# Adding tiles on VectorE before the products that make the means

### What does this kernel compute?

```python
def layernorm(x, g, b):
    xf = x.astype(jnp.float32)
    xc = xf - jnp.mean(xf, axis=-1, keepdims=True)
    var = jnp.mean(xc * xc, axis=-1, keepdims=True)
    return (xc * lax.rsqrt(var + EPS) * g.astype(jnp.float32) + b.astype(jnp.float32)).astype(x.dtype)
...
    a_out = jax.nn.silu(layernorm(cconv, conf_ln_g, conf_ln_b))
...
    y = y.reshape(bsz, L, D_INNER).astype(u.dtype) * jax.nn.silu(z)
    m_out = rmsnorm(y.reshape(bsz, L, N_SSM_GROUPS, D_INNER // N_SSM_GROUPS),
                    ssm_norm_g.reshape(N_SSM_GROUPS, D_INNER // N_SSM_GROUPS)).reshape(bsz, L, D_INNER)
    out = jnp.concatenate([a_out, m_out], axis=-1) @ w_out
```

### What was edited?

The three adds of `sum_tiles` turn 8 tiles into one (4 + 4, 2 + 2, 1 + 1), in the scratch tile that later holds the squares; one product then makes the mean. It is done once for the layer norm's sum, in VectorE's queue after it has taken item 3 and before a decode step, and once for the squares, in item 5 after the difference of item 6 and before the mask of item 5. On TensorE the first mean moves behind the projection that follows item 3. For groups 0 to 2 one add joins the two tiles of squares. A semaphore `tile_sums` takes the place of `ln_n`, whose part `ln_xc` takes over.

```diff
@@ -266,7 +266,7 @@
         ln_stat = sem("ln_stat")
         ln_xc = sem("ln_xc")
         ln_sq = sem("ln_sq")
-        ln_n = sem("ln_n")
+        tile_sums = sem("tile_sums")
         a_out_ready = sem("a_out_ready")
         dt_act = sem("dt_act")
         hrow_ready = sem("hrow_ready")
@@ -831,7 +831,7 @@
                     z0 = zs[:, 0:6, :]
                     a.activation(z0, z0, ACT.Silu)
                     for j in range(KD):
-                        act.wait_ge(ln_n, j // 2 + 1)
+                        act.wait_ge(ln_xc, j // 2 + 2)
                         a.activation(cat[:, j, :], cat[:, j, :], ACT.Silu, scale=par("ln_g", j), bias=par("ln_b", j))\
                             .then_inc(a_out_ready, 1)
                 if i in DECODE_ACT:
@@ -1082,22 +1082,23 @@
             project(NFIRST + 1)
             for i in range(2 * NG):
                 item(i)
-                if i == 3:
-                    pe.wait_ge(conv_done, KD - len(PE_CONV))
-                    pe.wait_ge(conv_s_done, 1)
-                    pe.wait_ge(proj_evac, POS["c", 7, 0] + 1)
-                    pe.wait_ge(btok_ready, 1)
-                    mean_of(cat, 7, mean_k).then_inc(ln_stat, 1)
                 if i == 5:
-                    pe.wait_ge(ln_sq, 1)
-                    mean_of(ln_sqr, 7, mean_k).then_inc(ln_stat, 1)
+                    pe.wait_ge(tile_sums, 2)
+                    mean_of(ln_sqr, 7, mean_k, n=1).then_inc(ln_stat, 1)
                 for n in AFTER_ITEM[i]:
                     project(n)
+                if i == 3:
+                    pe.wait_ge(btok_ready, 1)
+                    pe.wait_ge(tile_sums, 1)
+                    mean_of(ln_sqr, 7, mean_k, n=1).then_inc(ln_stat, 1)
 
             def group_mean(gr):
 
-                pe.wait_ge(gsq_ready, gr + 1)
-                mean_of(u, 3 + gr, mean_g, n0=2 * gr, n=2).then_inc(gstat, 1)
+                if gr < 3:
+                    pe.wait_ge(tile_sums, gr + 3)
+                else:
+                    pe.wait_ge(gsq_ready, gr + 1)
+                mean_of(u, 3 + gr, mean_g, n0=2 * gr, n=1 if gr < 3 else 2).then_inc(gstat, 1)
 
             def w_out_half(n, hf):
 
@@ -1564,12 +1565,21 @@
             dve.wait_ge(xbc_ready, NX // 2 + 1)
             v.tensor_tensor(dtx[:, :, :], xbc[:, 0:KD, NPR:T], chd[:, :, 0:8], ALU.mult).then_inc(dtx_ready, 1)
 
+            def sum_tiles(x):
+
+                link(v.tensor_tensor(ln_sqr[:, 0:4, :], x[:, 0:4, :], x[:, 4:8, :], ALU.add))
+                link(v.tensor_tensor(ln_sqr[:, 0:2, :], ln_sqr[:, 0:2, :], ln_sqr[:, 2:4, :], ALU.add))
+                v.tensor_tensor(ln_sqr[:, 0, :], ln_sqr[:, 0, :], ln_sqr[:, 1, :], ALU.add).then_inc(tile_sums, 1)
+
             difference(0)
             for i in range(2 * NG):
                 if i == NG:
                     dve.wait_ge(st_ready, NG)
                 if i + 1 < 2 * NG:
                     difference(i + 1)
+                if i == 5:
+                    dve.wait_ge(ln_sq, 1)
+                    sum_tiles(ln_sqr)
                 spread_done(i)
                 if i == NG:
                     dve.wait_ge(ln_stat, 1)
@@ -1579,7 +1589,7 @@
                     dve.wait_ge(g_root, 1)
                     for j in range(0, KD, 2):
                         v.tensor_tensor(cat[:, j:j + 2, :], cat[:, j:j + 2, :],
-                                        ps[:, 7, 0:T].unsqueeze(1).to_broadcast([P, 2, T]), ALU.mult).then_inc(ln_n, 1)
+                                        ps[:, 7, 0:T].unsqueeze(1).to_broadcast([P, 2, T]), ALU.mult).then_inc(ln_xc, 1)
                 take(i)
                 if i < 2:
                     scale_x(2 + i)
@@ -1587,6 +1597,11 @@
                     dve.wait_ge(out_ssm_p, 16)
                     dve.wait_ge(out_ssm_s, 16)
                     dve.wait_ge(out_conf, 32)
+                if i == 3:
+                    dve.wait_ge(conv_done, KD - len(PE_CONV))
+                    dve.wait_ge(conv_s_done, 1)
+                    dve.wait_ge(proj_evac, POS["c", 7, 0] + 1)
+                    sum_tiles(cat)
                 if i in DECODE_DVE:
                     decode(DECODE_DVE.index(i))
 
@@ -1595,6 +1610,11 @@
                 dve.wait_ge(y_s_ready, 2 * gr + 2)
                 v.tensor_tensor(cat[:, 8 + 2 * gr:10 + 2 * gr, :], cat[:, 8 + 2 * gr:10 + 2 * gr, :],
                                 zs[:, 2 * gr:2 * gr + 2, :], ALU.mult).then_inc(ycat_ready, 1)
+
+            def sum_squares(gr):
+
+                dve.wait_ge(gsq_ready, gr + 1)
+                v.tensor_tensor(u[:, 2 * gr, :], u[:, 2 * gr, :], u[:, 2 * gr + 1, :], ALU.add).then_inc(tile_sums, 1)
 
             def add_a(n):
 
@@ -1610,6 +1630,8 @@
             add_a(1)
             decode(5)
             gate_y(2)
+            sum_squares(0)
+            sum_squares(1)
             add_a(2)
             decode(6)
             add_a(3)
@@ -1617,6 +1639,7 @@
             decode(7)
             gate_y(3)
             add_a(5)
+            sum_squares(2)
             add_a(6)
             for gr in range(NG):
                 dve.wait_ge(g_root, gr + 2)
```

### What did one profiled run look like?

The page is one execution under the profiler, slowest core; times in us unless marked ns, Lnnn a source line. Parts: engine busy times, 40 slices in busy tenths (PEclk is TensorE's granted clock), DMA queues, the critical chain, the costliest instruction groups (busy, mean ns, idle before and its releaser), DMA issues.

```text
span 562.7 us, 7634 instructions
## 1 busy us (share of the span) xinstructions
PE 531.6 (94%) x2749; PEld 344.8 (61%) x2749; DVE 263.4 (47%) x791; ACT 162.6 (29%) x384; POOL 85.2 (15%) x103
## 2 busy tenths in 40 slices
PE   4999999998999999989898999999999999999993
PEld 3788888886767788878743343434343434444882
DVE  0799797645737664522640323232313131313653
ACT  3211311115367699232430101010101010203433
POOL 4000061713325206500000000000000000000000
PEclk9999999999999999999999999999999999999997
DMA  8833444487875578789989988999999999999001
GB/s 335 277 146 144 146 144 146 156 226 276 211 248 165 178 294 342 281 266 425 370 314 408 422 331 338 398 425 421 422 422 422 420 423 421 422 419 395 4 0 77
DMA packets 35692, 164.27 MB, mean 292 GB/s; under 512 B 5768, under 2 KB 12744, under 8 KB 19664
## 3 DMA queue, kind: packets, MB, share of 16 engines
q1 hardware_dynamic: 25200, 140.27, 64.2%
q0 software_dynamic: 5920, 21.27, 10.6%
q10 hardware_dynamic: 4544, 2.37, 1.6%
HBM read 155.06 MB, written 8.84 MB: 291 GB/s over the span
## 4 chain that ended last, share of the span: by engine, by line
PE 92%; DVE 4%; issue 1%; ACT 1%; POOL 1%; DVEq 0%; POOLq 0%; ACTq 0%
PE ps L1011 25%; PE ps L1273 20%; PE ps L1112 10%; PE ps L1303 10%; PE ps L1248 5%; PE ps L1336 5%; PE ps L960 2%; PE ps L1206 1%; PE ps L1175 1%; PE ps L1002 1%; PE ps L1200 1%; PE ps L978 1%; PE ps L1213 1%; PE ps L1037 1%; PE ps L1034 1%
## 5 line engine op out<-in xcount | busy, mean ns | idle before, releaser
L1011 PE MATMUL ps<-u,ring 128*128 128x264 f32 x640 | 143.9, 386 | 0.0
L1011 PEld LDWEIGHTS ps<-u,ring 128*128 128x128 f32 x640 | 121.4, 190 | 21.5 <-issue 0.8
L1273 PE MATMUL ps<-ring,xraw 128*64 128x512 f32 x464 | 102.8, 595 | 5.0 <-DVE glu L1783 4.9
L1273 PEld LDWEIGHTS ps<-ring,xraw 128*64 128x64 f32 x464 | 33.1, 137 | 63.3 <-issue 62.5
L1112 PE MATMUL ps<-cat,ring 128*128 128x264 f32 x256 | 58.0, 387 | 1.5 <-DVE cat L1624 1.5
L1303 PE MATMUL ps<-ring,xraw 128*64 128x512 f32 x256 | 58.5, 598 | 0.7 <-ACT xraw L923 0.7
L1112 PEld LDWEIGHTS ps<-cat,ring 128*128 128x128 f32 x256 | 48.4, 190 | 10.6 <-DVE cat L1624 1.9
L650 POOL DMA_INDIRECT xbc<-u_rows,slot_tok x8 | 7.6, 948 | 252.0 <-DVE slot_tok L1738 252.0
L1303 PEld LDWEIGHTS ps<-ring,xraw 128*64 128x64 f32 x256 | 16.9, 136 | 32.1 <-issue 28.8
L575 POOL TENSOR_TENSOR glu<-asg 128x256 f32<-128x256 f32 x8 | 21.4, 2669 | 96.1 <-ACT asg L722 96.1
L1783 DVE COPY glu<-ps 128x264 f32<-128x264 f32 x8 | 3.5, 432 | 68.2 <-PE ps L1313 68.2
(11 more groups left out here) (301 smaller groups left out, 617.9 us busy)
## 6 DMA issues: line engine op xcount, KB each, us to landing
ring<-in_w_moe SPq DMA_DIRECT2D x90, 1024.0 KB, 14.6
ring<-in_w_in SPq DMA_DIRECT2D x20, 1024.0 KB, 5.1
ring<-in_w_out SPq DMA_DIRECT2D x8, 1024.0 KB, 6.4
ring<-in_state_s POOLq DMA_DIRECT2D x8, 512.0 KB, 10.6
out_h_s_out<-ring POOLq DMA_DIRECT2D x8, 512.0 KB, 7.2
ring<-in_w_pleg SPq DMA_DIRECT2D x4, 1024.0 KB, 23.0
glu<-bc_rows POOLq DMA_DIRECT2D x4, 512.0 KB, 8.0
ring<-bc_rows POOLq DMA_DIRECT2D x4, 512.0 KB, 8.1
```

The source lines that it names most:

```text
L1011: ins = mm(ps[:, BANK[n], 0:T], wv[:, k, q * P:(q + 1) * P], u[:, k, :], start=(k == 0), stop=(k == KD - 1))
L1273: ins = mm(ps[e * CAP:(e + 1) * CAP, gu, :], xg[:, 4 * hf + k, e * CAP:(e + 1) * CAP], wk, start=(hf == 0 and k == 0), stop=(hf == 1 and k ...
```

### How fast was the old version?

| | before |
|---|---|
| time, median of 3 runs | 564.39 us (562.76 to 564.49) |
| the profiled execution's own span | 562.7 us |
| TensorE products (PE) | 531.6 us busy, 94%, 2749 instructions |
| VectorE (DVE) | 263.4 us busy, 47%, 791 |
| ScalarE (ACT) | 162.6 us busy, 29%, 384 |
| GpSimd (POOL) | 85.2 us busy, 15%, 103 |
| share of TensorE in the chain that ended last | 92% |
| share of VectorE in that chain | 4% |

### Faster or slower?

The edit cost 1.1% of the run time.

The changed kernel takes 570.71 us (median of 4 runs, 570.08 to 571.55) where the kernel before took 564.24 us beside it; the ratio is 1.0107 with a 95% interval of 1.0079 to 1.0136, about 6.0 us slower.

A forecast was written before the change was run, and what follows sets the result against it. The prediction took TensorE to bound the kernel, taking turns with VectorE between the scan's items. It summed 564.4 us + 2.0 us (late items) + 0.2 us (output product) to 566.6 us, range 563.8 to 568.8.

The forecast's parts named there:

- the 6.23 us of products saved there: Between the scan's items: the part of the 7.56 us for 17 tiles saved there; the other 1.33 us falls in the output product.
- One set of three adds takes 2.35 us: On VectorE: three adds estimated at 1.25 + 0.7 + 0.4 us, standing in its queue ahead of masks TensorE needs.
- Item 4 starts 0.7 us late, item 5 3.4 us, item 6 and all behind it 2.0 us: Between the scan's items: masks delayed by the adds make TensorE start these items late; 2.0 us enters the sum.
- The sum: Whole kernel: 564.4 us plus 2.0 us late from item 6 on plus 0.2 us in the output product, 566.6 us.
- In the output product the shorter group means give nothing or cost 0.2 us: Output product: three shorter means would give 1.33 us, but TensorE waits 1.5 us for the adds of groups 0 and 2.
- the 1.5 us: Output product: TensorE's estimated total wait for sums of groups 0 and 2, queued behind decode steps and gates of other groups.
- 563.8 us if the adds came early enough: Faster case: adds and squares come early, only the masks' 0.7 us stays and the group means return 1.33 us.
- 556.8 us if all waits were hidden: Extreme case for the whole kernel: no wait shows and the 7.56 us of removed products counts in full.
- 566.6 us, at most 568.8 us: Whole kernel time: predicted 566.6 us, range 563.8 to 568.8; chances faster 0.08, within 0.3% 0.42, slower 0.50.
- 1.6 us of slack ahead of item 4: Before item 4: masks were ready at 177.96 and TensorE came at 179.57 in the kernel before.

### Why was the prediction wrong?

**The main cause.** The changed kernel is 6.0 us slower because the layer norm adds stand in VectorE's queue ahead of the masks that TensorE needs for items 4 and 5 of the scan's eight. With the adds of the layer norm alone, and the group means as before, the kernel took 571.19 us against 564.47 us, the whole loss. Three things make up the 7.68 us by which the output product, the stage behind the items, starts late. The adds themselves: with the next two taken away (and the group means as before) it starts 2.41 us late and the kernel took 566.95 us, 1.0046 of the kernel before. A decode operation on VectorE meets an addition on GpSimd and waits for it: 2.46 us for one of 0.29 us, 2.19 us of the delay (4.60 us of delay with TensorE kept busy, less 2.41). And TensorE's clock: after a wait of 5.74 us it ran at 0.50 of full speed, and it fell again after a wait of 1.84 us; with products that nobody reads in those waits the clock stayed at 1.00 and the output product started 3.08 us earlier. The sizes of the last two depend on the order in which they are taken away: with the meeting alone avoided, by letting GpSimd's addition wait, the output product started 4.76 us earlier, which leaves 0.51 us to the clock (2.92 us late, less 2.41). With the meeting the clock took 3.08 us, or 1.54 where its second fall did not come (6.14 us late with the layer norm adds alone). So a part of what the clock cost was itself brought about by the meeting, which made the first wait 5.74 us long and not 3.58.

**Point by point.**

- *Between the items TensorE takes turns with VectorE, so the 6.23 us of products saved there are more than lost in waits.* Right. TensorE waited 9.7 us in three places for masks, against 0.3 us before.
- *One set of three adds takes 2.35 us.* Nearly: 2.62 us for the first (172.82 to 175.44) and 2.47 us for the squares (187.72 to 190.19).
- *Item 4 starts 0.7 us late, item 5 3.4 us, item 6 and all behind it 2.0 us.* This is the step that failed. As the price of the adds alone it was close: 0.86, 3.65 and 2.4 us with the side effects removed. In the changed kernel it was 3.03, 7.23, 6.02, and 7.68 us at the output product. The sum moved every VectorE operation behind the adds later at its old length and every TensorE product behind a wait at its old length; what the move would make them meet, and the clock, stood in it at nothing. The decode step that had run from 173.72 to 175.77, clear of GpSimd's addition at 177.40, was moved into it (2.46 us for its last operation instead of 0.29), and the products behind the long wait ran at half clock (4.82 us for a projection instead of 3.72).
- *In the output product the shorter group means give nothing or cost 0.2 us, since TensorE waits 1.5 us for the adds of groups 0 and 2, which queue behind decode steps.* In the changed kernel this stage gave 0.30 us, with a wait of 0.8 us for group 0's add and none for group 2's. The reason was right for group 0 only, and the 1.5 us was too small for that group: the wait was 2.24 us with the group adds alone, 2.23 us with GpSimd's addition held, and 2.24 us with TensorE kept busy, though the output product started 2.92 us and 4.60 us late in the last two. It did not shrink as TensorE came later, since the decode step ahead of the adds waits for ScalarE and GpSimd, whose work had moved with the items. In the changed kernel that decode step started 6.25 us later than with the group adds alone (81.30 against 75.05 us, counted from a product ahead of everything the change touches), but TensorE, held up once more by the half clock behind item 6, came 7.7 us late. That difference of 1.4 us is what made the wait 0.8 us. The group adds alone took 566.24 us against 563.73 us, a ratio of 1.0029 (0.9999 to 1.0058), with 1.69 us lost by the clock in that profile. This is also why the 3.1 us given back between the items with TensorE kept busy did not shorten the kernel (570.88 us): 1.4 us of it came back as a longer wait, and in that profile the products behind it ran at half clock.
- *563.8 us if the adds came early enough, 556.8 us if all waits were hidden.* They were not; no kernel with any of the adds had a lower median than the kernel before.
- *566.6 us, at most 568.8 us.* It was 570.71 us. The forecast of 2.2 us more than before lacked the two side effects, 2.19 and 3.08 us. The rest of the kernel took 1.09 us less than before in the profiled runs, with its last norm at full clock instead of half; that is luck as far as is known, and without it the miss would have been larger.

### What carries over to other kernels?

Work taken off the busiest engine and put into another engine's in-order queue is worth only what the slack of that queue allows at that place: here 1.6 us of slack ahead of item 4 and none ahead of item 5, against 2.6 and 2.5 us of adds. When a stretch of one engine's queue is moved later, look in the timeline for what it will then run beside; a shift of 2.2 us made an operation of 0.29 us last 2.46 us. And a wait of TensorE is to be priced with the products behind it: here 24 of them took 1.69 us more while the clock was down.

### What did the runs show of the hardware?

- VectorE and GpSimd held each other up, in both directions. In the changed kernel a VectorE operation with two inputs in SBUF, the memory on the chip that the engines share, that began 0.02 us after GpSimd's addition (176.82, 2.33 us) ended at 179.30, 0.15 us after it; in the kernel before, GpSimd's addition that began at 177.40, while VectorE worked on the carry masks (177.27 to 177.96), took 2.79 us instead of 2.35. The Trainium skill, "SBUF — State Buffer", section "SBUF: two separate sides", says that the two engines share a pair of ports as an exclusive lock: where a VectorE operation with two inputs in SBUF and a GpSimd operation that reads SBUF overlap, the one that starts first keeps the ports for its whole instruction; both traces agree.
- Waits of the same length did not always bring TensorE's clock down. After waits of 5.74 and 5.91 us it was at 0.50, and after 3.58 and 3.17 us it fell too. After 1.84 us ahead of item 6 it fell in the changed kernel and did not with the layer norm adds alone (1.84 us too). After the wait for group 0's add it fell in three profiles (the group adds alone and TensorE kept busy, 2.24 us, and the first mean as before, 2.23 us) and did not with GpSimd held (2.23 us). So the same wait can leave the clock up or bring it down, and one such fall cost up to 1.7 us here; what decides it stays open.
